# Gated linear attention: weight splits moved from GpSimd to VectorE, tokens turned earlier, two score levels rearranged

### What does this kernel compute?

```python
q, k, v, g, a = jnp.split(h @ w_in, split_at, axis=-1)      # 512, 512, 1024, 1024, 32 columns
logit = jnp.einsum('blzr,zrd->zbld', a.reshape(b, l, 2, GLA_RANK), w_a2) + b_a2[:, None, None, :]
log_a = jax.nn.log_sigmoid(logit.astype(jnp.float32)) / GLA_GATE_NORM
# per direction z and head, within a chunk:
cum = jnp.cumsum(gi, axis=2)
decay = exp(cum_i - cum_j) where j is not after i, else 0
attn = jnp.einsum('bhid,bhjd,bhijd->bhij', qi, ki, decay)
o = attn @ vi + (qi * exp(cum)) @ s;   s_new = s * exp(last) + (ki * exp(last - cum))^T @ vi
# then: rms_norm(o_f + o_b), times silu(g), times w_out
```

### Which lines change?

- The plan of slots: queries and keys from the fourth on, the values and the output gate are split by VectorE; GpSimd keeps four slots. VectorE's program becomes a sequence of gate, split and slab steps. TensorE's sums and turns of the four vectors, and ScalarE's copies of them, stand at other places.
- The front: the latent tokens are turned in one row ahead of steps 2 to 5 of the first modulation vector, not two tiles before each step.
- The core: the level of size 64 takes its factors straight from the cumulative gate, by ScalarE with a bias from the middle of each chunk (head 0 still by differences), in a buffer of its own. Its score tile shares a bank with that of size 32, which is made as 64 x 64 blocks, and one masked copy takes both. The level of size 1 uses plain keys and one difference instead of two.

```diff
-    feature_major("gla_qk", g[:, 0:1024])
-    token_major("gla_v", g[:, 1024:2048])
-    feature_major("gla_g", g[:, 2048:3072])
+    feature_major("gla_qk", g[:, 0:1024], "act", ["pool"] * FIRST + ["dve"] * (KD - FIRST))
+    token_major("gla_v", g[:, 1024:2048], "dve")
+    feature_major("gla_g", g[:, 2048:3072], "act", "dve")
...
+        for n in range(KD, 2 * KD):
+            self.turn_tokens(pe, n)
         for i in range(2, 6):
-            self.turn_tokens(pe, KD + 2 * i - 4)
-            self.turn_tokens(pe, KD + 2 * i - 3)
             self.step(pe, i)
...
-                for i in range(g0 + KD - a0):
-                    b.load(sp, a0 + i + RAW)
-                    vectors.load(sp, max(3, 2 * i - 5))
+                for i in range(RAW, g0 + KD - a0):
+                    b.load(sp, a0 + i)
+                    vectors.load(sp, max(3, i - 3 + 2 * (i > 14) + max(0, i - 19)))
+                vectors.load(sp, 4 * KD - 1)
+                b.stream(sp, "gla_g")
...
-                b.split_weights(pool, "pool", g0 + KD - 1)
+                b.split_weights(pool, "pool", a0 + FIRST)
...
-                    if j == KD - 2:
-                        vectors.sum(pe, 0)
-                    if j == KD - 1:
-                        vectors.turn(pe, 0)
+                vectors.sum(pe, 0)
 
                 for s in range(2 * VS):
                     b.products_by_token(pe, "gla_v", s, b.tokens)
                     if s == 0:
                         logits(KD - 1)
-                    if s == VS - 1:
+                        vectors.turn(pe, 0)
+                    if s == VS:
                         vectors.sum(pe, 1)
-                    if s == VS:
+                    if s == VS + 1:
                         vectors.turn(pe, 1)
-                    if s == 2 * VS - 1:
-                        vectors.sum(pe, 2)
                 for j in range(KD):
                     b.products(pe, "gla_g", j, ALL, b.input(ALL))
                     if j == 0:
+                        vectors.sum(pe, 2)
+                    if j == 2:
                         vectors.turn(pe, 2)
-                    if j == 3:
+                    if j == 5:
                         vectors.sum(pe, 3)
-                    if j == 4:
+                    if j == 6:
                         vectors.turn(pe, 3)
...
@@ VectorE in gla_project
-                added = 0
-                for n in range(2 * GH):
+
+                def sum_gates(n):
                     z, h = n // GH, n % GH
-                    if n % GH == 0:
-                        for m in range(added, added + 6):
-                            vectors.add(dve, m)
-                        added += 6
                     dve.wait_ge(b.sem("softplus_ready"), b.nth("softplus_ready", n + 1))
...
-                    vectors.add(dve, added)
-                    added += 1
-                    if n == 5:
+
+                vectors.add(dve, 0)
+                vectors.add(dve, 1)
+                for j in range(4):
+                    b.split_weights(dve, "dve", a0 + RAW + j)
+                    vectors.add(dve, 2 + j)
+                for n in range(4):
+                    sum_gates(n)
+                    b.split_weights(dve, "dve", a0 + 2 * RAW + n)
+                    vectors.add(dve, 6 + n)
+                vectors.add(dve, 10)
+                vectors.add(dve, 11)
+                for n in range(4, 2 * GH):
+                    sum_gates(n)
+                    b.split_weights(dve, "dve", a0 + 2 * RAW + n)
+                    vectors.add(dve, 8 + n)
+                    if n == 6:
                         vectors.finish(dve, 0, False)
-                for m in range(added, 4 * KD):
-                    vectors.add(dve, m)
-                    if m == 3 * KD - 1:
+                for i in range(KD + 1):
+                    b.split_weights(dve, "dve", a0 + 4 * RAW + i)
+                    if i < KD:
+                        vectors.add(dve, 16 + 2 * i)
+                        vectors.add(dve, 17 + 2 * i)
+                    if i == 4:
                         vectors.finish(dve, 1, False)
-                vectors.finish(dve, 2, False)
+                    if i == 7:
+                        vectors.finish(dve, 2, False)
                 vectors.finish(dve, 3, False)
...
@@ gla_core: differences
+        def subtract_next(dve, o, h):
+            o, x, y = o, cum[:, 0, h, :], cum[:, 1, h, :]
+            step = y.offset - x.offset
+            dve.tensor_tensor(bass.AP(o.tensor, o.offset + 1, [o.ap[0], [-1, 2], [2, T // 2]]),
+                              bass.AP(x.tensor, x.offset + 1, [x.ap[0], [step - 1, 2], [2, T // 2]]),
+                              bass.AP(x.tensor, x.offset, [x.ap[0], [step + 1, 2], [2, T // 2]]),
+                              ALU.subtract).then_inc(b.tick("diffs_ready"), 1)
...
@@ gla_core: scores on TensorE
+                    w = P // 2 if it == 2 else P
+                    for o in range(0, P, w):
+                        for t in range(TT):
+                            cols = slice(t * P + o, t * P + o + w)
+                            if it == 0:
+                                x, y = kT[:, h, cols], qT[:, h, cols]
+                            elif it == 1:
+                                x, y = halves[:, 1, cols], halves[:, 0, cols]
+                            elif it == NL:
+                                x, y = kT[:, h, cols], bq[:, r % DEEP, cols]
+                            else:
+                                x, y = ak[:, r % DEEP, cols], bq[:, r % DEEP, cols]
+                            ins = pe.matmul(b.psum[o:o + w, SCORE[m % 2], cols], x, y, start=t == 0, stop=t == TT - 1,
+                                            skip_group_check=True)
...
@@ gla_core: factors of size 64 on ScalarE
+                def half_factors(h, i):
+                    if i == 0:
+                        act.wait_ge(b.sem("score_made"), b.nth("score_made", (h - 1) * NI + 2))
+                    if h == 1 and i == 0:
+                        act.wait_ge(b.sem("hat_edges"), b.nth("hat_edges", 1))
+                    for z in range(2):
+                        for c in range(CH):
+                            at = c * P + (1 - z if i == 0 else z) * P // 2
+                            cols = slice(at, at + P // 2)
+                            ins = act.activation(halves[:, i, cols], cum[:, z, h, cols], ACT.Exp,
+                                                 bias=middles[:, i, z, h, c:c + 1], scale=(1 - 2 * i) * INV)
+                    if i:
+                        ins.then_inc(b.tick("halves_ready"), 1)
...
@@ gla_core: VectorE's loop over heads h and levels n
-                        q = h * NL + n
-                        dve.wait_ge(b.sem("factors_ready"), b.nth("factors_ready", q + 1))
-                        x = sides[:, q % DEEP]
-                        dve.tensor_tensor(x, x, qk[:, h], ALU.mult).then_inc(b.tick("sides_ready"), 1)
-                        if q == 0:
+                        r = h * NR + n - 1
+                        if n == 0:
+                            dve.wait_ge(b.sem("halves_ready"), b.nth("halves_ready", h + 1))
+                            x, y = halves[:], qk[:, h]
+                        else:
+                            dve.wait_ge(b.sem("factors_ready"), b.nth("factors_ready", r + 1))
+                            x, y = (sides[:, r % DEEP], qk[:, h]) if n < NR else (bq[:, r % DEEP, :], qT[:, h, :])
+                        dve.tensor_tensor(x, x, y, ALU.mult).then_inc(b.tick("sides_ready"), 1)
+                        if n == 0 and h == 0:
                             make_masks()
                         if n == 0 and h:
                             take_score(h - 1, NI - 1)
-                        take_score(h, n)
+                        if n != 1:
+                            take_score(h, n)
```

More of the change, by code:

```diff
@@ L60 @@
 AM = 2 * SLOT // P
-SHARED = {"mixed_gated": "maps_combined", "mixed_squared": "rows_final", "power_added": "rows_ready", "vectors_added": "unit_made", "group_summed": "unit_scaled", "group_turned": "top_made", "group_flat": "top_ready",
+SHARED = {"halves_ready": "unit_scaled", "mixed_gated": "maps_combined", "mixed_squared": "rows_final", "power_added": "rows_ready", "vectors_added": "unit_made", "group_summed": "unit_scaled", "group_turned": "top_made", "group_flat": "top_ready",
           "group_copied": "prob_ready", "group_biased": "prob_scaled", "group_shifted": "prob_turned",
@@ L132, in plan @@
         for n, (src, kt, w) in enumerate(sources):
[L133 to L137, removed]
+            part = low if isinstance(low, str) or low is None else low[n]
+            self.slots.append((src, kt, w, part))
+            self.split_nth.append(self.splits[part] + 1 if part else None)
+            self.round_nth.append(self.splits["act"] + 1 if part else None)
+            if part:
+                self.splits[part] += 1
                 self.splits["act"] += 1
@@ L151, in plan @@
```

(115 more changed lines are left out.)

### What does the profiler show before the change?

The page is one execution under the profiler, slowest core; times in us unless marked ns, Lnnn a source line. Parts: engine busy times, 40 slices in busy tenths (PEclk is TensorE's granted clock), DMA queues, the critical chain, the costliest instruction groups (busy, mean ns, idle before and its releaser), DMA issues. The chain is left out here.

```text
span 2555.8 us, 35021 instructions
## 1 busy us (share of the span) xinstructions
PE 2398.3 (94%) x13624; PEld 1946.7 (76%) x13624; DVE 1566.1 (61%) x2326; ACT 1200.1 (47%) x2028; POOL 519.0 (20%) x303
## 2 busy tenths in 40 slices
PE   6987889999999998989999999999999989989989
PEld 4765777878788887688998766577777877768779
DVE  4896977868645766577675453542565345454675
ACT  2743635423327433556454345653365243556364
POOL 2340000000007434200003430004211135303310
PEclk9999999999999999999999999999999989999999
DMA  7653524666425332436663230313222233334335
GB/s 272 218 178 121 165 67 131 205 183 190 140 74 134 106 91 75 132 108 165 187 178 107 66 98 19 91 50 88 64 69 66 83 89 87 102 95 120 83 83 149
DMA packets 416076, 302.11 MB, mean 118 GB/s; under 512 B 10211, under 2 KB 389193, under 8 KB 414889
## 3 DMA queue, kind: packets, MB, share of 16 engines
q1 hardware_dynamic: 414800, 299.45, 40.3%
q10 hardware_dynamic: 1112, 0.44, 0.1%
HBM read 298.80 MB, written 1.05 MB: 117 GB/s over the span
## 5 line engine op out<-in xcount | busy, mean ns | idle before, releaser
L221 POOL TENSOR_TENSOR weights_lo<-wslots,weights_hi 128x1024 fp32r<-128x1024 f32 x158 | 389.0, 2470 | 872.7 <-ACT weights_hi L211 872.0
L211 ACT ACTIVATE weights_hi<-wslots 128x1024 fp32r<-128x1024 f32 x398 | 418.0, 1054 | 270.6 <-PE psum L274 208.1
L274 PE MATMUL psum<-input_hi,weights_hi 128*128 128x512 f32 (+1 forms) x1400 | 502.4, 359 | 5.0 <-PEq L1001 1.8
L274 PE MATMUL psum<-input_lo,weights_hi 128*128 128x512 f32 (+1 forms) x1400 | 489.3, 350 | 0.0
L274 PE MATMUL psum<-input_hi,weights_lo 128*128 128x512 f32 (+1 forms) x1400 | 489.1, 349 | 0.0
L221 DVE TENSOR_TENSOR weights_lo<-wslots,weights_hi 128x1024 fp32r<-128x1024 f32 x240 | 296.3, 1243 | 139.9 <-ACT weights_hi L211 139.6
L274 PEld LDWEIGHTS psum<-input_hi,weights_hi 128*128 128x128 f32 x1400 | 265.4, 190 | 52.8 <-issue 13.4
L274 PEld LDWEIGHTS psum<-input_lo,weights_hi 128*128 128x128 f32 x1400 | 264.8, 189 | 38.6 <-issue 3.1
L274 PEld LDWEIGHTS psum<-input_hi,weights_lo 128*128 128x128 f32 x1400 | 264.5, 189 | 37.6
L274 PE MATMUL psum<-ffn_hidden_hi,weights_hi 128*128 128x512 f32 (+1 forms) x512 | 173.5, 339 | 0.0
L274 PE MATMUL psum<-ffn_hidden_lo,weights_hi 128*128 128x512 f32 (+1 forms) x512 | 172.0, 336 | 0.0
(11 more groups left out here) (499 smaller groups left out, 4860.7 us busy)
## 6 DMA issues: line engine op xcount, KB each, us to landing
wslots<-w_in SPq DMA_DIRECT2D x132, 512.0 KB, 4.0
wslots<-ffn_w SPq DMA_DIRECT2D x128, 512.0 KB, 4.6
wslots<-ssd_w_in SPq DMA_DIRECT2D x49, 512.0 KB, 4.0
h<-w_ada SPq DMA_DIRECT2D x32, 512.0 KB, 4.8
wslots<-ada_w SPq DMA_DIRECT2D x32, 512.0 KB, 4.7
wslots<-gla_w_in SPq DMA_DIRECT2D x25, 512.0 KB, 5.5
input_raw<-ada_w SPq DMA_DIRECT2D x24, 512.0 KB, 4.0
ada_slab<-ada_w SPq DMA_DIRECT2D x24, 512.0 KB, 3.8
```

Of the source, the lines that this page charges most:

```text
L211: act.activation(self.part(self.whi_r, n), self.slot(n), ACT.Copy)\
L221: engine.tensor_tensor(self.part(self.wlo_r, n), self.slot(n), self.part(self.whi, n), ALU.subtract)\
L274: ins = pe.matmul(out_of(self.bank(g)), l, r, start=first and i == 0, stop=last and i == len(pairs) - 1, skip_group_check=not (first and l ...
```

### How fast was the old version?

| | before |
|---|---|
| time, median of 3 runs | 2561.54 us (2556.58 to 2565.09) |
| the profiled execution | 2557.59 us, span 2555.8 us |
| PE busy | 2398.3 us, 94% |
| DVE busy | 1566.1 us, 61% |
| ACT busy | 1200.1 us, 47% |
| POOL busy | 519.0 us, 20% |

### What was expected?

VectorE was taken to run gapless in the projection, its order making TensorE wait, and to be saturated in the core. 2561.5 - 10 (projection) - 10 (core) = 2541.5 us; predicted 2541 us, 8 in 10 between 2530 and 2555.

### Did it help?

Run time went down by 0.65%.

The changed kernel takes 2542.69 us, median of 5 runs (2541.38 to 2548.94), against 2558.37 us of the kernel before in the same session (2556.58 to 2565.09): ratio 0.9935, 95% interval 0.9923 to 0.9947, so 14 to 20 us less. The profiled execution took 2542.69 us, its span is 2539.8 us, 16.0 us under the span before.

What follows compares the result with a forecast made beforehand.

Steps and rivals of the forecast that it cites:

- 10 us from the projection: Projection: TensorE's waits for value-tile banks and slab sums come back, 10 us, little more or less.
- 10 us from the core: Core: VectorE is saturated, and 10 of the 12.2 us of its work removed come back as time.
- nothing from the front: Front: it still ends with its last slab of weights, so no gain there.
- the 9.7 us: Projection: TensorE's waits, 6.1 us for value-tile banks and 3.6 us for slab sums, all expected back.
- 27 us of collision back: Projection: VectorE's 56 slab sums lose their excess from colliding with GpSimd's splits, 56 x 0.49 = 27 us.
- 26 us of splits in: Projection: 21 splits of 1.243 us, 26 us, move onto VectorE.
- the load hardly changes: Projection: VectorE's load stays about equal, 27 us back against 26 us in; only its order changes.
- The strongest rival: Projection: splits behind gates and slabs starve TensorE in some twenty slots, 20 us or more lost, 2572 us; slower 0.07.
- 5.7 us: Projection: a slot of gate, split and slab on VectorE, claimed the same as 24 matmuls of some 0.23 us.
- the 12.2 us taken off VectorE: Core, four heads: half differences 4.1, finest subtraction 2.8, masked copy 2.9, half a multiply 2.4 us removed.
- 2.2 us off its 12.2: Core: only 10 of 12.2 us taken; ScalarE gains sixteen short exponentials in three heads, with some 8 us slack in 20.

### Why was the prediction right, and where a size was off?

The forecast was 10 us from the projection, 10 us from the core and nothing from the front, 2541 us. Measured were 2542.69 us, with 8.5 us up to VectorE's first instruction of the core and 7.4 us from there to its first instruction of the output stage.

**The main cause in the projection** is that TensorE no longer stands still twice. Before, it stood 6.1 us until ScalarE had copied value tiles out of the PSUM banks that TensorE needed next, and 3.6 us for VectorE's sums of slabs; after, 1.5 and 1.9 us. That is 6.3 us, not the 9.7 us that the forecast took for all of it. From TensorE's first product to the core's start the gain is 9.0 us, and for the other 2.7 us the clock accounts, which the forecast had left out. Behind both waits of before TensorE's granted clock fell to 0.50 and it did 14 matmuls in 4 us; after, the clock stays at 1.00 there and it does 19 to 22. So some six matmuls of 0.23 us are missing behind each wait, by this estimate 2.8 us. It was luck that two errors of opposite sign, 3.4 us of wait that stayed and 2.7 us of clock, made the sum come near. The new front, with the first product 0.6 us later, makes 8.5 of the 9.0 us.

**Both halves of the change are needed.** The forecast had taken the splits' move as neutral for VectorE's load (27 us of collision back, 26 us of splits in) and the order as the cause. The load was read rightly: slab sums from 95.3 to 68.7 us, splits 25.5 us. The order is a cause: with the splits on VectorE but four slab sums put ahead of the fifth gate, TensorE stood 7.5 us for the value tiles' banks, the core started 8.9 us later than with the change (some 1.6 us of that from a fall of the clock before the moved sums began), and the kernel took 2549.44 us. But the order is not enough: with the new order and the splits on GpSimd (2547.32 us), the banks came in time, while slab sums of 1.79 us instead of 1.28 came late, TensorE stood 7.1 us for them, and the core started 7.4 us later than with the change. What failed is the step from "the load hardly changes" to "the move doesn't matter": the load moved from slab sums, which TensorE asks for at fixed places, to splits, of which VectorE has the lead. That most of this cost is waiting, and no slower feeding, is shown by asking for two of the sums one slot later with the splits still on GpSimd: the core started 5.4 us earlier. The time didn't show it (2547.61 us, intervals that overlap), so that part rests on the trace alone.

**The strongest rival**, VectorE's in-order program starving TensorE of splits at a price of 20 us or more, did not come. TensorE has no wait for a split in the trace after; VectorE waits 18.7 us for rounded weights instead, so it keeps the lead. A gate step with split and slab took 6.1 us, of which VectorE stood 0.6 us for ScalarE's gate. The forecast had 5.7 us and called that the same as 24 matmuls of 0.23 us, which are 5.5 us.

**The core** was right in kind and 2.6 us too large. The mis-sized term is the 12.2 us taken off VectorE, which added up the mean durations of instructions. On a saturated VectorE the next instruction starts before the listed end of the last, as its timeline in the kernel before shows (start, listed duration; x2 is two instructions in one row):

```profile
225.34 1.22 DVE L1841 TENSOR_TENSOR gla_sides<-gla_sides,gla_qk 128x1024 f32<-128x1024 f32 x1
226.48 0.72 DVE L1806 COPY_PREDICATED gla_score<-gla_masks,psum 128x512 f32<-128x512 uint8 x1
227.09 1.28 DVE L1593 TENSOR_TENSOR gla_sides<-gla_cum 128x512 f32<-128x512 f32 x2
228.29 1.22 DVE L1841 TENSOR_TENSOR gla_sides<-gla_sides,gla_qk 128x1024 f32<-128x1024 f32 x1
```

From start to start a multiply is 1.14 us, a masked copy 0.61, a pair of differences 1.20. A multiply of half the size is 0.61 us from start to start after the change, so 0.53 us less than a whole one. By these, ten differences, four copies and four halved multiplies are 10 x 0.60 + 4 x 0.61 + 4 x 0.53 = 10.6 us, against 9.7 us by which VectorE's busy time fell in the core's main stretch (104.7 to 95.0 us); the last 0.9 us are not accounted for. And 2.2 us of new idle time stand against that: at the start of the last two heads VectorE has become quicker than TensorE and waits twice 1.0 us for the diagonal's score. 9.7 - 2.2 leaves the 7.5 us by which that stretch shortened. The forecast too took 2.2 us off its 12.2, but for ScalarE, and there it was wrong: ScalarE's 48 short exponentials (335 ns each by the list and, as they overlap, 12.1 us of busy time) cost nothing that a wait of VectorE shows. With the core changed alone, the core became 7.8 us shorter from mark to mark and the kernel took 2550.59 us against 2557.17.

### What carries over to other kernels?

When an engine in order feeds several readers, its total load says little: ask which of its results a reader waits for at a fixed place, and whether that result comes in time; here either repair without the other left the core's start, in its trace, within 1.1 us of the old one, and both together moved it by 8.5 us. A stall of the matmul engine can be dearer than its length, since it may come back at half the clock (here by estimate 2.8 us on top of 9.7 us of waits): price both. Size what is taken off a saturated engine from start to start on its timeline, not by the mean durations of its groups.

### What did the runs show of the hardware?

- VectorE's slab sums, two operands in SBUF, took 1.25 to 3.42 us with GpSimd's splits running (mean 1.77) and 1.28 us without; 13 of the 56 sums took 3.35 us or more, each of them beside a split, and no other took more than 1.29 us; the cumulative scans 1.75 to 2.27 us on average beside them and 1.22 without. In the Trainium skill, "SBUF — State Buffer", section "Who interferes with whom", a VectorE instruction with two SBUF inputs contends with a GpSimd instruction that reads SBUF. The trace agrees, with these 13 sums lengthened by 2.1 us each beside splits of 2.3 to 3.5 us.
- GpSimd's splits were longer too: 2.97 us on average with VectorE in the new order and 2.72 us before, against 2.36 us for the four at the start of the changed kernel.
- TensorE's granted clock fell to 0.50, the lower of its two levels, in the projection after waits of 2.2 to 7.5 us, and stayed at 1.00 after those of 1.5 and 1.9 us. It also fell with no wait in front: at 76 to 80 us, behind six matmuls of 32 x 512 in 2.84 us, its mean in the changed kernel was 0.55 to 0.60, while with the front's old order it stayed at 1.00 behind the same six. In four of the eight traces it fell there; why in these is not shown.
- With loads asked for 9.7 us earlier (27.2 us, not 36.9), the last piece of the loads already under way came later: the weight loads that waited for it started at 39.75 us, not 39.10. That the one delayed the other is likely, as only the front's order differs, but was not shown apart.
